# S5 mixer: channels and blocks exchanged by TensorE transposes instead of through DRAM

## The diff under test

Both layout exchanges stay on the chip: TensorE transposes 128x128 tiles of `uT` into PSUM, VectorE copies them regrouped to `turned_u`, TensorE transposes those again, and ScalarE copies the result to `Ub`. The outputs take one such turn. In the output products the operands trade places: the blocks' inputs and states (32 columns) are the stationary operand, the tables (128 columns) move, and four groups write four column tiles of one bank, 192 products in place of 64 within blocks and 64 from states. The within-block tables no longer use the ring's rotation: 32 loads put them into the unused tails of the four slots. The memory projections change places: `kv1_0` runs ahead of `cw0`, `kv1_1` and half of `kv1_2` while VectorE scans, the other half after the outputs, `kv1_3` around the norm of the cross-attention. The list of chunks has 18 in place of 20 entries. Banks are dealt out anew for this (not shown). In `project` the loop over the two halves becomes an argument, and `norm_of_x` takes a function that it calls between the squares and the root.

```diff
--- before.py
+++ after.py
@@ -242,19 +242,21 @@
-        sK = ar(9120, 2048).rearrange("p (g k m) -> p g k m", g=2 * PIECE, k=2 * TAU)[0:S5_M, :, :, :]
+        sK = ar(9120, 2048).rearrange("p (k g m) -> p k g m", g=2 * PIECE, k=2 * TAU)[0:S5_M, :, :, :]
 ...
-        uT = ar(0, 2048).rearrange("p (n t) -> p n t", t=T)
-        Ub = ar(2048, 2048).rearrange("p (g j) -> p g j", j=BLOCKS)
+        uT = ar(0, 2048).rearrange("p (n k q j) -> p n k q j", n=2, k=TAU, q=4)
+        Ub = ar(2048, 2048).rearrange("p (n g q j) -> p n g q j", n=2, g=8, q=4)
+        turned_u = ar(4096, 2048).rearrange("p (n g k m) -> p n g k m", n=2, g=8, k=TAU)
         Z = ar(4096, 2048).rearrange("p (w g) -> p w g", w=2)
 ...
-        Yb = ar(9216, 2048).rearrange("p (g j) -> p g j", j=BLOCKS)
-        yT = ar(4096, 2048).rearrange("p (n t) -> p n t", t=T)
+        Yb = ar(2048, 2048).rearrange("p (n k g m) -> p n k g m", n=2, k=TAU, g=8)
+        yT = ar(4096, 2048).rearrange("p (n k q j) -> p n k q j", n=2, k=TAU, q=4)
+        within = [ring[:, i, DENSE:SLOT].rearrange("p (k g m) -> p k g m", k=TAU, g=16) for i in range(RING)]
@@ -288,9 +290,7 @@
-        dK = nc.dram_tensor("s5_k", [S5_M, 2 * PAIRS, 2 * TAU * S5_M], F32, kind="Internal").ap()
-        dU = nc.dram_tensor("s5_u", [D, T], F32, kind="Internal").ap()
-        dY = nc.dram_tensor("s5_y", [D, T], F32, kind="Internal").ap()
+        dK = nc.dram_tensor("s5_k", [RING, S5_M, 2 * TAU, 16, S5_M], F32, kind="Internal").ap()
@@ -476,21 +487,17 @@
-        second = [("cw0", "u_01"), ("cw1", "u_11"), ("kv1_0", "kv1_01"), ("kv1_1", "kv1_11"), ("s5_W1_0", None),
-                  ("s5_W1_1", None), ("s5_T_0", None), ("s5_T_1", None), ("s5_W2_0", None), ("s5_W2_1", None),
-                  ("kv1_2", "kv1_21"), ("kv1_3", "kv1_31"), ("glu0", "gate0"), ("glu1", "gate1"), ("glu2", "gate2"),
-                  ("glu3", "gate3"), ("wq1_0", "q1_01"), ("wq1_1", "q1_11"), ("wo1_0", "xo1_01"), ("wo1_1", "xo1_11")]
+        second = [("kv1_0", "kv1_01"), ("cw0", "u_01"), ("cw1", "u_11"), ("s5_W1_0", "Z10"), ("s5_W1_1", "Z11"), ("kv1_1", "kv1_11"),
+                  ("kv1_2", "kv1_21"), ("s5_W2_0", "Y01"), ("s5_W2_1", "Y11"), ("glu0", "gate0"), ("glu1", "gate1"), ("glu2", "gate2"),
+                  ("glu3", "gate3"), ("kv1_3", "kv1_31"), ("wq1_0", "q1_01"), ("wq1_1", "q1_11"), ("wo1_0", "xo1_01"), ("wo1_1", "xo1_11")]
 ...
         turn_slot += -(turn_slot + len(second)) % RING
         for name, last in second:
             if name.startswith("s5_"):
-                i = int(name[-1])
 ...
+                src = A["dense"][n_dense + names.index(name)]
+            chunk(name, turn_slot % RING, src, last)
             turn_slot += 1
@@ -601,18 +608,15 @@
                 if name.startswith("s5_"):
-                    sp.wait_ge(S({"W1": "W1_stored", "T_": "K_stored", "W2": "W2_stored"}[name[3:5]]), 16 * PIECES)
-                if name.startswith("s5_T"):
-
-                    for kappa in range(TAU):
-                        row, sigma = S5_M * kappa, TAU - 1 - kappa
-                        sp.dma_start(ring[row:row + S5_M, slot, 0:DENSE].rearrange("p (g c) -> p g c", g=PAIRS),
-                                     dK[:, PAIRS * src:PAIRS * (src + 1), (TAU - sigma) * S5_M:(2 * TAU - sigma) * S5_M])\
-                          .then_inc(S("s5_T_filled"), 16)
-                    sp.wait_ge(S("s5_T_filled"), 16 * TAU * (src + 1))
-                    sp.sem_inc(S(f"slot{slot}_filled"), 16)
-                    continue
+                    sp.wait_ge(S(f"{name[3:5]}_stored"), 16 * PIECES)
                 sp.dma_start(ring[:, slot, 0:src.shape[-1]], src).then_inc(S(f"slot{slot}_filled"), 16)
+                if name == "s5_W1_0":
+                    sp.wait_ge(*is_filled("fo3"))
+                    sp.wait_ge(S("K_stored"), 16 * PIECES)
+                    for i in range(RING):
+                        for kappa in range(TAU):
+                            sp.dma_start(within[i][S5_M * kappa:S5_M * (kappa + 1), :, :, :], dK[i, :, kappa + 1:kappa + 1 + TAU, :, :])\
+                              .then_inc(S(f"within{i}_filled"), 16)
@@ -653,7 +657,7 @@
-                pool.dma_start(dK[:, 8 * p:8 * p + 8, :], sK.rearrange("p g k m -> p g (k m)")).then_inc(S("K_stored"), 16)
+                pool.dma_start(dK[p // 2, :, :, 8 * (p % 2):8 * (p % 2) + 8, :], sK).then_inc(S("K_stored"), 16)
@@ -865,8 +871,11 @@
             def cross_attention(l):
-                norm_of_x(f"norm_xat{l}")
+                values = lambda half: copy_bank(f"kv1_3{half}", vN[:, half, 512:1024])
+                norm_of_x(f"norm_xat{l}", (lambda: values(0)) if l else None)
                 round_normed(f"xat{l}")
+                if l:
+                    values(1)
@@ -963,45 +972,48 @@
             act.wait_ge(*is_filled("fo3"))
             norm_of_x("norm_mix1")
-            for c in range(2):
+            for half in range(2):
+                copy_bank(f"kv1_0{half}", flat(kT[:, 2 * half:2 * half + 2, :]))
+
+            def copy_inputs(c, half):
+                name = f"u_{c}{half}"
+                act.wait_ge(*is_filled(name))
+                act.activation(uT[:, c, :, 2 * half:2 * half + 2, :].rearrange("p k q j -> p q k j"),
+                               bank(name)[:, :].rearrange("p (q k j) -> p q k j", q=2, k=TAU), ACT.Copy).then_inc(read(name), 1)
+
+            def copy_groups(n):
                 for half in range(2):
-                    copy_bank(f"u_{c}{half}", flat(uT[:, 4 * c + 2 * half:4 * c + 2 * half + 2, :]))
-            act.wait_ge(*was_read("u_11"))
-            by_channel = lambda a: a.rearrange("(n p) t -> p n t", p=P)
-            by_group = lambda a: a.rearrange("(g m) (s j) -> m g s j", m=S5_M, j=BLOCKS)
-            act.dma_start(by_channel(dU), uT).then_inc(S("u_stored"), 16)
-            act.wait_ge(S("u_stored"), 16)
-            for kappa in range(TAU):
-                act.dma_start(Ub[S5_M * kappa:S5_M * (kappa + 1), :, :], by_group(dU)[:, :, TAU - 1 - kappa, :]).then_inc(S("u_blocks"), 16)
-            for c in range(2):
-                for half in range(2):
-                    copy_bank(f"kv1_{c}{half}", flat(kT[:, 4 * c + 2 * half:4 * c + 2 * half + 2, :]))
-            for w in range(2):
-                for half in range(2):
-                    copy_bank(f"Z{w}{half}", Z[:, w, half * 512:(half + 1) * 512])
+                    copy_bank(f"ub{n}{half}", Ub[:, n, 4 * half:4 * half + 4, :, :].rearrange("p g q j -> p (g q j)"))
+
+            def copy_states(w, half):
+                copy_bank(f"Z{w}{half}", Z[:, w, half * 512:(half + 1) * 512])
+
+            copy_inputs(0, 0)
+            copy_inputs(0, 1)
+            copy_inputs(1, 0)
+            copy_inputs(1, 1)
+            copy_groups(0)
+            copy_states(0, 0)
+            copy_groups(1)
+            copy_states(1, 0)
+            copy_states(0, 1)
+            copy_states(1, 1)
+            for half in range(2):
+                copy_bank(f"kv1_1{half}", flat(kT[:, 4 + 2 * half:6 + 2 * half, :]))
+            copy_bank("kv1_20", vN[:, 0, 0:512])
             act.wait_ge(S("states"), 1)
-            for half in range(2):
-                for quarter in (2 * half, 2 * half + 1):
-                    copy_bank(f"Y{quarter}", Yb[:, 16 * quarter:16 * quarter + 16, :].rearrange("p g j -> p (g j)"))
-                for quarter in (2 * half, 2 * half + 1):
-                    act.wait_ge(*was_read(f"Y{quarter}"))
-                groups = slice(PAIRS * half, PAIRS * half + PAIRS)
-                for tau in range(TAU):
-                    act.dma_start(by_group(dY)[:, groups, tau, :], Yb[S5_M * tau:S5_M * (tau + 1), groups, :]).then_inc(S(f"y_stored{half}"), 16)
-            for half in range(2):
-                blocks = slice(4 * half, 4 * half + 4)
-                act.wait_ge(S(f"y_stored{half}"), 16 * TAU)
-                act.dma_start(yT[:, blocks, :], by_channel(dY)[:, blocks, :]).then_inc(S(f"y_loaded{half}"), 16)
             round_dense_weights(group_start["glu0"])
-            for half in range(2):
-                copy_bank(f"kv1_2{half}", vN[:, half, 0:512])
+            for n in range(2):
+                name = f"Y{n}0"
+                act.wait_ge(*is_filled(f"Y{n}1"))
+                act.activation(Yb[:, n, :, 0:4, :].rearrange("p k g m -> p g k m"),
+                               bank(name)[:, :].rearrange("p (g k m) -> p g k m", g=4, k=TAU), ACT.Copy).then_inc(read(name), 1)
+            copy_bank("kv1_21", vN[:, 1, 0:512])
             for n in range(KT):
-                act.wait_ge(S("y_skipped"), n + 1)
-                act.activation(h[:, n, :], yT[:, n, :], ACT.Gelu_apprx_tanh).then_inc(S("gelu"), 1)
+                act.wait_ge(S("y_skipped"), 2 * (n // 4) + 2)
+                act.activation(h[:, n, :].rearrange("p (k j) -> p k j", k=TAU), yT[:, n // 4, :, n % 4, :], ACT.Gelu_apprx_tanh).then_inc(S("gelu"), 1)
                 act.wait_ge(S("gelu"), n + 1)
```

(220 more changed lines are left out.)

3 lines of the change are left out of this document (removed).

## The computation

```python
def s5_mixer(h, w_in, a_re, a_im, log_dt, b_re, b_im, c_re, c_im, d, w_glu):
    bsz, seq, _ = h.shape
    u = (h @ w_in).astype(jnp.float32)
    ug = u.reshape(bsz, seq, S5_GROUPS, S5_GROUP)
    ...
    bu_re = jnp.einsum('bsgm,gpm->bsgp', ug, bb_re)
    bu_im = jnp.einsum('bsgm,gpm->bsgp', ug, bb_im)
    ...
    _, _, x_re, x_im = lax.associative_scan(
        _complex_affine_combine, (a_seq_re, a_seq_im, bu_re, bu_im), axis=1)
    y = jnp.einsum('bsgp,gmp->bsgm', x_re, c_re) - jnp.einsum('bsgp,gmp->bsgm', x_im, c_im)
    y = y.reshape(bsz, seq, D_MODEL) + d * u
    z = jax.nn.gelu(y).astype(h.dtype) @ w_glu
    val, gate = jnp.split(z, 2, axis=-1)
    return val * jax.nn.sigmoid(gate)

def cross_attention(h, mem_n, wq, wkv, wo):
    q = (h @ wq)...
    k, v = jnp.split(mem_n @ wkv, 2, axis=-1)
    ...

# layer 1 of the trunk; layer 0 (another mixer, its attention, a dense SwiGLU) runs before it
x = x + s5_mixer(rmsnorm(x, mix_norm_g[1]), ...)
x = x + cross_attention(rmsnorm(x, xattn_norm_g[1]), mem_n, ...)
x = x + moe_swiglu(rmsnorm(x, ffn_norm_g[1]), ...)
return rmsnorm(x, final_norm_g)
```

## Where the time went without the edit

| what | us |
|---|---|
| time, median of 3 (lowest to highest) | 1891.76 (1890.14 to 1896.08) |
| the profiled execution, its own time | 1893.4 |
| its span | 1891.2 |
| TensorE busy, 93% of the span | 1759.9 |
| VectorE busy, 64% | 1214.2 |
| ScalarE busy, 45% | 855.5 |
| granted TensorE clock, mean (share of full speed) | 0.956 |
| last TensorE matmul of layer 0's SwiGLU begins at | 713.18 |
| first matmul of the input projection `cw0` begins at | 723.06 |
| TensorE waits ahead of it, for the `cw0` weights | 5.1 |
| last 18 matmul instructions of `kv1_3` begin at 894.72 and take | 7.72 |
| TensorE waits in 712 to 1010: for a norm's squares (2 times) | 4.0 |
| for the normed input of the cross-attention (`h_rounded`) | 4.7 |
| the 64 instructions of `kv1_2` and `kv1_3` together, busy | 30.0 |

### One profiled run, no edit

The page is one execution under the profiler, slowest core; times in us unless marked ns, Lnnn a source line. Parts: engine busy times, 40 slices in busy tenths (PEclk is TensorE's granted clock), DMA queues, the critical chain, the costliest instruction groups (busy, mean ns, idle before and its releaser), DMA issues.

```text
span 1891.2 us, 24050 instructions
## 1 busy us (share of the span) xinstructions
PE 1759.9 (93%) x10026; PEld 1505.1 (80%) x10026; DVE 1214.2 (64%) x1388; ACT 855.5 (45%) x956; POOL 21.7 (1%) x31
## 2 busy tenths in 40 slices
PE   7998888999899998699989899999999999999996
PEld 6777877579799997586978788888888888888884
DVE  2236455535787784042445788888788888888883
ACT  2313010224444441003344567666666666666772
POOL 0000000000000000000000000000000000000000
PEclk9899999999899999857989899999999999999999
DMA  5332100154256526985533589898888888898971
GB/s 196 124 134 89 45 1 1 45 222 174 117 184 227 198 62 241 127 204 169 195 134 135 209 345 370 309 367 333 343 339 340 340 339 344 336 352 327 348 286 43
DMA packets 63825, 411.03 MB, mean 217 GB/s; under 512 B 21600, under 2 KB 31840, under 8 KB 34784
## 3 DMA queue, kind: packets, MB, share of 16 engines
q1 hardware_dynamic: 41136, 390.74, 55.6%
q10 hardware_dynamic: 20016, 9.26, 2.4%
q0 software_dynamic: 2560, 9.44, 1.6%
HBM read 396.83 MB, written 12.58 MB: 216 GB/s over the span
## 4 chain that ended last, share of the span: by engine, by line
PE 80%; DVE 8%; DMA 6%; ACT 3%; issue 2%; ACTq 1%; POOL 0%; DVEq 0%; POOLq 0%
PE ps L1106 17%; PE ps L1108 17%; PE ps L1107 17%; PE ps L1121 8%; PE ps L1132 4%; DMA s_w<-arena 3%; PE ps L1610 2%; PE ps L1631 1%; PE ps L1551 1%; PE ps L1562 1%; DVE arena L1997 1%; PE ps L1239 1%; PE ps L1234 1%; PE ps L1226 1%; PE ps L1376 1%
## 5 line engine op out<-in xcount | busy, mean ns | idle before, releaser
L2289 DVE TENSOR_TENSOR ring_rounded<-ring,arena_rounded 128x2048 fp32r<-128x2048 f32 x132 | 298.1, 2287 | 52.1 <-ACT arena_rounded L1027 51.7
L1107 PE MATMUL ps<-ring_rounded,arena_rounded 128*128 128x512 f32 x704 | 277.2, 394 | 0.0
L1106 PE MATMUL ps<-arena_rounded 128*128 128x256 f32 (+1 forms) x720 | 246.1, 342 | 13.0 <-DVE h_rounded L1964 9.3
L1027 ACT ACTIVATE arena_rounded<-ring 128x2048 fp32r<-128x2048 f32 x132 | 247.4, 1910 | 0.0
L1108 PE MATMUL ps<-arena_rounded,ring_rounded 128*128 128x256 f32 x736 | 209.1, 284 | 0.0
L1106 PEld LDWEIGHTS ps<-arena_rounded 128*128 128x128 f32 x720 | 137.2, 191 | 28.4 <-issue 11.4
L1997 DVE TENSOR_TENSOR arena<-arena 128x32 f32<-128x32 f32 (+7 forms) x227 | 99.6, 480 | 92.6 <-ACT arena L693 78.5
L1107 PEld LDWEIGHTS ps<-ring_rounded,arena_rounded 128*128 128x128 f32 x704 | 132.4, 188 | 29.6
L1121 PE MATMUL ps<-h,ring 128*128 128x256 f32 x640 | 142.3, 385 | 5.1 <-DMA ring<-dense_dram 5.1
L1986 DVE TENSOR_TENSOR ring_rounded<-ring,arena_rounded 128x1024 fp32r<-128x1024 f32 x48 | 56.5, 1222 | 141.0 <-ACT arena_rounded L850 141.0
L1069 ACT ACTIVATE arena<-ps 128x256 f32<-128x256 f32 x88 | 33.9, 385 | 243.9 <-PE ps L1108 243.9
(11 more groups left out here) (353 smaller groups left out, 3672.1 us busy)
## 6 DMA issues: line engine op xcount, KB each, us to landing
ring<-moe_dram SPq DMA_DIRECT2D x88, 2048.0 KB, 7.7
ring<-moe_dram SPq DMA_DIRECT2D x88, 1024.0 KB, 7.4
ring<-dense_dram SPq DMA_DIRECT2D x31, 2048.0 KB, 7.9
ring<-ffn_dram SPq DMA_DIRECT2D x11, 3072.0 KB, 10.6
s_w<-arena POOLq DMA_DIRECT2D x16, 512.0 KB, 11.7
ring<-s_w SPq DMA_DIRECT2D x4, 2048.0 KB, 8.4
ring<-s_k SPq DMA_DIRECT2D x16, 256.0 KB, 14.7
x<-x_dram ACTq DMA_DIRECT2D x1, 1024.0 KB, 4.9
```

Source lines behind the costliest of these rows:

```text
L1027: act.activation(high_part, words, ACT.Copy).then_inc(S("weights_high"), 1)
L1106: pe.matmul(out, rows, high_part, start=start, stop=False, skip_group_check=True)
L1107: pe.matmul(out, rows, low_part, start=False, stop=False, skip_group_check=True)
L2289: dve.tensor_tensor(rest, words, in_float32(high_part), ALU.subtract).then_inc(S("weights_low"), 1)
```

## Forecast, written ahead of the run

Bound by TensorE's chain plus the inputs' DRAM trip: a 119 us path and 5 us earlier start bring the GLU 65 us sooner; less `kv1_3`, net about 57, shaded a few us, gives 1838 us, range 1820 to 1860.

## On the chip

The edit saved 4.2% of the run time.

The changed kernel takes 1812.93 us (median of 4, 1810.98 to 1816.86), the kernel before 1892.55 us (1890.14 to 1896.08). The ratio is 0.9575, interval 0.9551 to 0.9599: 79.6 us saved.

What follows compares the result with a forecast made beforehand.

Steps and rivals of the forecast that it cites:

- What bounds the stage: S5 stage: TensorE's own chain plus the inputs' trip through DRAM bind it, 179 us from projection to the end of `kv1_3`.
- Why the clock was at half: S5 stage before: after the wait for the inputs TensorE gets 0.50 of its clock; both output kinds take 27.5 + 27.4 us.
- The outputs, 17 us: Output products: 384 instructions, 23 us at 60 ns each, less if four tiles overlap better; 17 taken.
- Block sums, 11 us: Block sums on the new path to the GLU: 9 us at full clock or 19 at half, 11 taken.
- Projections, 73 us: New path to the GLU: input projection 30 us, `kv1_0` and `kv1_1` 28, `kv1_2` 15.
- Transposes and exposed copies, 18 us: New path to the GLU: transposes 8 us, exposed copies and the GELU chain about 10.
- a net 7 us: Around the next norm: `kv1_3` comes back at 15 us but fills about 8 us of waits.
- The start 5 us earlier: Start of the S5 stage: 5 us earlier, as `kv1_0` loads into a free slot before the SwiGLU ends and covers the norm.
- Later stages unchanged: Stages behind the S5 stage and the next norm: should be unchanged.
- The way to a slower kernel, 1912 us: Outputs 82 us without column-tile overlap at half clock, table loads delaying weights some 20 us: about 1912 us; slower, chance 0.02.
- 119 us forecast: New path from the input projection to the GLU's start: terms sum to 119 us, GLU near 837 instead of 902.
- 3 of caution: Whole kernel: net saving of about 57 us shaded by a few us for copies that expose more than counted.

## Looking back

### Why the prediction was right in direction and wrong in size

The main cause of the measured outcome: the S5 mixer's output products went from 54.8 us to 10.7 us, which is 44.1 of the 81.6 us that the traces differ by ahead of the GLU. With the operands alone put back (tables stationary, 32 or 64 columns moving) the changed kernel took 1852.25 us instead of 1812.93, its outputs 52.5 us. The form has two effects. One is the clock: the old form's 256 instructions in 52.5 us are 205 ns each; with the old kernel kept busy by useless products, its state products ran at full clock in 14.24 us for 128, 111 ns each, so by estimate the same work would be about 28 us, and some 24 us of the gain is clock. The other is speed at the same clock, from these 28 to 10.7 us, and it rests on the order: the swapped products take 36.0 us, more than the 28, when they stay on one column tile at a time, and 10.7 us when they go round four, both at 1.00.

Step by step:

- **What bounds the stage: right.** It said that TensorE's chain and the inputs' way through DRAM set the time. The DRAM wait of 18.7 us is gone, and with only that trip put back, in larger pieces and uncovered, the kernel took 1830.51 us. In the changed kernel one stretch of this chain, 772 to 794 us, is held by VectorE's scan, with 0.9 us of wait.
- **Why the clock was at half: incomplete.** The prediction put 0.50 "after that wait" and left it there. The wait does lower the clock (0.60 on average over 24 us of idle time with the trip put back), but the block sums brought it back then, in 9.8 us in all. The old output products lose it too, with no wait: put back alone, they saw it fall from 1.00 to 0.5 some 2.5 us into them, while TensorE was busy without a gap. With the old kernel's two waits filled by useless products it gained only 10.3 us of the 32 expected. That run does not part wait from products: its clock fell in a pause of 4.4 us in the middle of the block sums and stayed at 0.5 through 29.2 us of products within blocks. The Trainium skill, page "TensorE: Matmul & The Clock Gate", Part 1, says that the gate sets the clock by how busy the array has been. The wait agrees with it (0.61 in the 18 us of idle time before); the old products show that a TensorE that the profile calls busy can still lose the clock.
- **The outputs, 17 us: mis-sized, and the largest miss in the part up to the GLU.** The prediction took 60 ns an instruction from products on two row tiles as the upper bound and hoped for overlap. Measured: 28 ns each, 10.7 us. The Trainium skill, page "TensorEngine Tiling (Array Packing)", Performance Considerations, names this case, 32 moving columns: swap the operands and use four column tiles. That page's table under Theoretical Speedup gives up to 4 times for a dimension of at most 32. Going round the tiles gives 3.4 here (94 to 28 ns an instruction).
- **Block sums, 11 us (between 9 at full and 19 at half clock): mis-sized.** 7.9 us; the clock was 1.00 throughout. The 18.8 us before were not all half clock: 4.7 of them were a pause of TensorE that the changed kernel does not have.
- **Projections, 73 us: 70.3.** The 128 instructions for `cw0` and `cw1` averaged 233 ns (29.8 us) in a stretch with a mean clock of 0.97; at 1.00 they take 219 ns (28.0 us).
- **Transposes and exposed copies, 18 us: 14.** Input turns 3.3, waits 2.1, and 8.6 from the last value projection to the GLU's steady pace, the output turns among them.
- **`kv1_3`, the last chunk of the memory's values, comes back around the next norm with a net 7 us (15 less 8 of waits): mis-sized.** It cost 1.6 us net: from the end of the GLU to the end of the q projection 42.3 us became 43.9, with its 13.7 us of work inside. The prediction counted the two waits (3.2 and 4.7 us) and put what they do to the clock at nothing: the norm's sums had taken 5.4 us and now took 3.5, and the q projection, whose first 4 us had run at 0.50, took 26.7 us in place of 29.1. Together the two are 4.3 us. With both halves put ahead of the sums the kernel took 1816.8 us, 5.0 more.
- **The start 5 us earlier: right**, 723.06 to 718.05. Later stages unchanged: right.
- **The way to a slower kernel, 1912 us,** needed column tiles that do not overlap, a clock at half in the outputs, and 20 us of delay from the table loads. These terms, 65 and 20 us on top of 1835, make 1920 and not 1912. With one tile at a time the clock stayed at 1.00 and the kernel took 1836.09 us.

The sum: 119 us forecast from 718 to the GLU's steady pace against 102.4 measured (16.6), 7.6 behind it (5.4 for `kv1_3`, 2.2 of the GLU's work done ahead of that point), and 3 of caution make 27 of the 28 us between the 54 forecast (1891.76 to 1838) and the 82 of the traces; between the medians the miss is 25 us. All these misses have the same sign, and more than a third of them is two terms: a pace read from products on two tiles was taken for products on four (6.3), and waits were counted without what they cost behind them in clock (4.3). In the changed kernel the granted clock is 1.00 in every stretch from 713 to 907.8 us.

### What to carry to other kernels

Products with few moving columns under a 128-wide table were slow twice here. Their time did not follow the columns: 128 instructions took 27.45 us with 32 columns and 27.36 with 64, the weight load busy throughout. And TensorE lost its full clock on the 32-column ones even when busy. Make the small operand stationary and go round four column tiles of a bank. The order matters as much as the swap: the outputs took 52.5 us in the old form, 36.0 swapped with one tile after the other, and 10.7 going round. Independent projections are well spent in the waits of a dependent chain, where they save the wait itself (22.0 us under the scan, 4.7 at the norm) and the clock behind it (2.0 us in the outputs). When costing such a change, take each duration from a row at the clock that the new stage will have.

### What the runs showed of the hardware

- The granted clock fell from 1.00 to 0.5 in products of 128x128 float32 tables with 32 moving columns while TensorE was busy for every microsecond (seen with the old operands put back into the changed kernel, 1852.25 us), and the 64-column products between them did not bring it back. The same 64-column state products, behind 9.2 us of 256-column ones, ran 14.2 us at 1.00. Which of the two shapes, or their order, decides was not separated. In the kernel before, 27.45 us of the 32-column products back to back began and ended at 0.50.
- Products of 32 stationary and 128 moving columns on four column tiles held the clock at 1.00, and raised it from 0.5 after 22 us of idle time, at a cost of 2.0 us.
- While the within-block tables were being loaded from DRAM in many small pieces, TensorE stood for 4.7 us (kernel before) and 4.4 us (the same with its waits filled by useless products) in the middle of the block sums, not at a wait of the program, with the DMA share of those stretches above 1.1. In the second of these the clock fell within this pause. The changed kernel has no such pause. Its cause stays open.
